# Scattering an expert item's output after the first up block of the next item

## The edit

On TensorE the scatter of item i-1 moves behind the first up block of item i. On VectorE the additions to h of item i-1 move behind the gating product of step 0 of item i. The instructions, their operands and what each waits for stay as they are.

```diff
@@ vector engine, item(i, first)
                 split_item(i, range(6, 8))
+                gate_up(i, 0, 4)
                 if not first:
                     add_item(i - 1)
-                gate_up(i, 0, 4)
                 split_item(i, range(8, 10))
@@ tensor engine, item(i, first)
                 wait(pe, silu_done, i * STEPS)
                 first_gate(i)
+                wait(pe, gated_done, i * STEPS)
+                item_columns(i, 2, bank[1])
                 if not first:
                     scatter(i - 1)
-                wait(pe, gated_done, i * STEPS)
-                item_columns(i, 2, bank[1])
 
                 pe.wait_ge(silu_done, i * STEPS + 1)
                 item_columns(i, 4, bank[0])
                 pe.wait_ge(gated_done, i * STEPS + 1)
                 wait(pe, h_added, 4 * i)
                 item_turn()
```

## The program it belongs to

```python
def swiglu(h, w_gate, w_up, w_down):
    return (jax.nn.silu(h @ w_gate) * (h @ w_up)) @ w_down

def moe_swiglu(h, w_router, w_gate, w_up, w_down):
    ...
    logits = (hf @ w_router).astype(jnp.float32)
    top_v, top_i = lax.top_k(logits, TOP_K)
    gates = jax.nn.softmax(top_v, axis=-1)
    comb = jnp.sum(jax.nn.one_hot(top_i, N_EXPERTS, dtype=jnp.float32) * gates[..., None], axis=1)
    y = jnp.zeros_like(hf)
    for e in range(N_EXPERTS):
        y = y + comb[:, e:e + 1] * swiglu(hf, w_gate[e], w_up[e], w_down[e])
    return y.reshape(bsz, s, d)
```

## The kernel as it stood

| | |
|---|---|
| median of 3 timed runs | 1425.25 us (1425.16 to 1427.28) |
| profiled execution, span | 1424.4 us |
| TensorE matmul busy | 1386.9 us (97%), 6353 instructions |
| TensorE weight load busy | 1145.9 us (80%) |
| VectorE busy | 1119.8 us (79%) |
| ScalarE busy | 934.9 us (66%) |
| chain that ended last | PE 90%, issue 3%, DVE 3%, ACT 3% |
| DMA | 415.32 MB, mean 292 GB/s |

### One profiled run, no edit

How to read it: one execution, slowest core, us unless ns; L and a number is a source line. 1 busy time by engine, 2 the same in 40 slices (tenths; PEclk the granted TensorE clock), 3 DMA queues, 4 the chain that set the end, 5 groups by cost and what they waited for, 6 DMA issues and landing times.

```text
span 1424.4 us, 18098 instructions
## 1 busy us (share of the span) xinstructions
PE 1386.9 (97%) x6353; PEld 1145.9 (80%) x6353; DVE 1119.8 (79%) x956; ACT 934.9 (66%) x863; POOL 1.5 (0%) x7
## 2 busy tenths in 40 slices
PE   7999999999889999999999999999999999999997
PEld 6888888888678887888888788788878878887885
DVE  4655444579677889888888988888898888889885
ACT  5653444559566777677677767767676776768673
POOL 0000000000000000000000000000000000000000
PEclk9999999999879999999999999999999999999999
DMA  8535555250167898999999899989999998999992
GB/s 315 200 143 202 196 202 193 106 190 1 76 241 268 342 371 331 355 375 354 351 355 370 332 358 370 343 348 364 373 338 350 375 347 335 376 363 344 346 366 95
DMA packets 58208, 415.32 MB, mean 292 GB/s; under 512 B 6465, under 2 KB 6721, under 8 KB 8130
## 3 DMA queue, kind: packets, MB, share of 16 engines
q1 hardware_dynamic: 57600, 413.08, 76.0%
q10 hardware_dynamic: 578, 1.84, 0.4%
HBM read 413.84 MB, written 1.05 MB: 291 GB/s over the span
## 4 chain that ended last, share of the span: by engine, by line
PE 90%; issue 3%; DVE 3%; ACT 3%; DMA 0%; DVEq 0%; SPq 0%; ACTq 0%
PE bank L951 26%; PE bank L949 26%; PE bank L950 26%; PE bank L1193 3%; PE bank L967 3%; PE bank L1292 2%; ACT w_hi L292 1%; DVE xT_lo L882 1%; DVE w_lo L573 1%; DVE xT_lo L864 1%; PE bank L1318 1%; PE bank L1306 1%; PE bank L1321 1%; PE bank L1309 0%; DMA h<-x_in_dram 0%
## 5 line engine op out<-in xcount | busy, mean ns | idle before, releaser
L919 DVE TENSOR_TENSOR w_lo<-raw,w_hi 128x2048 fp32r<-128x2048 f32 x192 | 428.2, 2285 | 35.6 <-ACT w_hi L532 35.6
L949 PE MATMUL bank<-w_hi,xT_hi 128*128 128x512 f32 (+1 forms) x1148 | 450.3, 392 | 0.0
L951 PE MATMUL bank<-w_hi,xT_lo 128*128 128x512 f32 (+1 forms) x1148 | 444.7, 387 | 0.0
L950 PE MATMUL bank<-w_lo,xT_hi 128*128 128x512 f32 (+1 forms) x1148 | 443.5, 386 | 0.0
L573 DVE TENSOR_TENSOR w_lo<-raw,w_hi 128x2048 fp32r<-128x2048 f32 x144 | 322.8, 2286 | 36.2 <-ACT w_hi L292 36.2
L532 ACT ACTIVATE w_hi<-raw 128x2048 fp32r<-128x2048 f32 x192 | 349.9, 1917 | 0.0
L292 ACT ACTIVATE w_hi<-raw 128x2048 fp32r<-128x2048 f32 x144 | 269.2, 1933 | 19.9 <-PE bank L951 11.6
L951 PEld LDWEIGHTS bank<-w_hi,xT_lo 128*128 128x128 f32 x1148 | 215.6, 188 | 44.9
L950 PEld LDWEIGHTS bank<-w_lo,xT_hi 128*128 128x128 f32 x1148 | 216.0, 188 | 41.9
L949 PEld LDWEIGHTS bank<-w_hi,xT_hi 128*128 128x128 f32 x1148 | 215.7, 188 | 41.4
L949 PE MATMUL bank<-w_hi,hT_hi 128*128 128x512 f32 x528 | 206.1, 390 | 0.0
(11 more groups left out here) (208 smaller groups left out, 938.4 us busy)
## 6 DMA issues: line engine op xcount, KB each, us to landing
raw<-experts_dram SPq DMA_DIRECT2D x336, 1024.0 KB, 6.9
raw<-trunk_dram SPq DMA_DIRECT2D x55, 1024.0 KB, 4.9
h<-x_in_dram SPq DMA_DIRECT2D x2, 512.0 KB, 4.6
out_dram<-raw SPq DMA_DIRECT2D x4, 256.0 KB, 2.1
raw<-bands_dram ACTq DMA_DIRECT2D x1, 768.0 KB, 9.7
raw<-w_spatial_dram ACTq DMA_DIRECT2D x1, 512.0 KB, 3.8
raw<-norm_final_dram SPq DMA_DIRECT2D x1, 512.0 KB, 3.4
raw<-w_pool_dram ACTq DMA_DIRECT2D x1, 256.0 KB, 9.2
```

The lines of the kernel that those rows point to most:

```text
L919: dve.tensor_tensor(w_lo[:, s, :], raw_at(m % RING), w_hi[:, s, :].bitcast(F32), ALU.subtract).then_inc(lo_split, 1)
L949: pe.matmul(dst, a_hi, b_hi, start=first, stop=False)
L950: pe.matmul(dst, a_hi, b_lo, start=False, stop=False)
L951: return pe.matmul(dst, a_lo, b_hi, start=False, stop=last)
```

## Expected

TensorE was taken to set the pace, with VectorE's additions limiting the gain: seven turns of 0.82 us make 5.7 us, and 1425.25 - 5.7 = 1419.5 us, range 1417.5 to 1422.3.

## On the chip

New time over old: 0.9955, so close to no change.

| | before | after |
|---|---|---|
| median of the timed runs | 1425.91 us (1425.16 to 1427.28, 4 runs) | 1419.31 us (1419.19 to 1421.57, 4 runs) |
| profiled execution, span | 1424.4 us | 1417.7 us |
| TensorE matmul busy | 1386.9 us (97%) | 1384.2 us (98%) |
| VectorE busy | 1119.8 us (79%) | 1119.5 us (79%) |
| ScalarE's splits at line 292 waiting for TensorE, 540 to 1300 us | 9.4 us | 1.5 us |

The ratio is 0.9955, with a 95% interval of 0.9943 to 0.9967: 6.6 us faster. The forecast was 1419.5 us.

What follows compares the result with a forecast made beforehand.

Steps and rivals of the forecast that it cites:

- TensorE sets the pace, so that a gap on it is worth its length: Expert part: TensorE sets the pace; closing the scatter's gap of 1.02 us at the load gives 0.9 us per turn.
- the up block's weights are ready and nothing new is waited for there: Between first gate and scatter: 24 matmuls of the first up block can run, unit 3 being split at 675.97; nothing added.
- product and additions end at the same time in either order: On VectorE, busy without a gap: reordered, product and additions together still end at about 689.08.
- the transposes of the gated block, which wait for the last addition to h, would take back 0.05 to 0.1 us of each 0.9: TensorE arrives there at about 689.05, additions end about 689.08: slack used up, a turn gives 0.8 to 0.85 us.
- The rival, additions that end 1.5 us later than reckoned and 4 us lost: TensorE waits at the transposes every turn, 7 x 0.6 = 4 us lost, 1429.5 us; chance of slower 0.04.

## Looking back

### Why the prediction was right, and where its sum was off

**The main cause.** The kernel became faster because TensorE no longer stands still for 0.9 us in each of the seven turns between expert items. Before, its scatter waited there for the weighted rest, which VectorE finished some 1 us too late (677.29 against 676.32): TensorE's weight loads, which come every 0.23 us, had a gap of 1.02 us, and the profile counts 7.4 us in seven such waits. After, the first up block runs in that place, and the rest is written 4.5 us before the scatter loads (676.11 against 680.61). An item went from 123.80 to 122.88 us, and 7 x 0.92 = 6.4 us, of 6.7 us by which the spans differ (1424.4 and 1417.7) and 6.6 us by which the medians do (1425.91 and 1419.31). The other 0.2 to 0.3 us lie ahead of the first turn, where nothing was changed, and their cause stays open: the second item's gather starts at 538.57 instead of 538.81.

It is shown from two sides. With the scatter moved on TensorE and VectorE's order left as it was, the kernel took 1420.02 us; with the scatter left in its place and the rest written ahead of one weight split on VectorE, it took 1419.58 us; the kernel before took 1426.43 us beside them. Two unlike edits that have only the closed gap in common give the same 122.9 us for an item.

**That TensorE sets the pace, so that a gap on it is worth its length: right.** Its matmuls are busy for 1386.9 of 1424.4 us, and in the expert part its loads have only one other wait, of 2.2 us in seven turns. 0.9 us at the gap became 0.92 us in the length of an item. VectorE (79% busy) took the difference out of its slack: its waits at line 910 for the upper part of the transposed block, which ScalarE writes, fell from 36.1 to 30.7 us, which is 0.9 us for each of the six items in that stretch.

**That the up block's weights are ready and nothing new is waited for there: right.** Its first load follows the first gate block after one ordinary step of 0.23 us.

**That product and additions end at the same time in either order: right.** With the scatter moved, they ended 26.47 us after the start of the turn's gather with the product first (687.90 - 661.43) and 26.48 us with the additions first (688.43 - 661.95). With only this exchange, and the scatter in its old place, the kernel took 1426.71 us beside 1426.43 us. VectorE is busy without a gap from the rests of the gathered values to the additions, so an exchange inside that stretch moves no end of it. For the measured time, this half of the change does nothing that the runs can show.

**That the transposes of the gated block, which wait for the last addition to h, would take back 0.05 to 0.1 us of each 0.9: wrong, and this is why 5.7 us was forecast and 6.4 us came from the turns.** The step put the load of the transposes beside the end of the additions and took a late load for lost time. The load was indeed 0.1 us late in the turn shown (687.96 against 687.86), and the profile lists 0.6 us of such waits in four turns. But the next block's load came 0.56 us after the moment at which the late one was due, as it did before. A load runs ahead of its matmul, and that lead covers a small delay: the matmul of the late load began at 688.09, one step of 0.23 us after 687.86, on time. With the scatter moved and VectorE's old order the load was 0.17 us late, and an item still took 122.9 us. When the delay was made 2.3 us, the stream behind it moved by 2.14 us: about 0.2 us of a late load is free here. The Trainium skill, "TensorE: Matmul & The Clock Gate", section "Architectural detail: the array is 16× 32×32, not 1× 128×128", says that TensorE's queue can pull weight loads ahead of matmuls in flight. The traces agree: in the steady stream each load here stands one step of 0.23 us ahead of its matmul.

**That the time came within 0.2 us of the forecast (1419.31 against 1419.5) is in part luck.** The gain was 6.6 us and not 5.7. The sum started from 1425.25 us, the median of three runs; with the fourth the median before is 1425.91 us, 0.7 us higher, and this covers most of the gain that the sum left out.

**The rival, additions that end 1.5 us later than reckoned and 4 us lost: did not happen, and a larger delay cost more than its way of reckoning gives.** The additions ended at 687.90, 0.04 us past the moment at which the transposes' load was due. But this is an edge: with one weight split of 2.28 us put ahead of them, the kernel took 1443.31 us instead of 1419.31. The transposes were then 2.3 us late, for which the rival's reckoning, the delay less the gap, gives 7 x (2.3 - 0.9) = 9.8 us lost against the kernel before; 16.9 us were (1443.31 against 1426.43). What a delay of 1.5 us costs was not run. In the profile of that kernel 14.9 us are the waits, and 6.4 us go with four stretches of 3.4 us at 1.2 instead of 2.4 GHz that follow them.

### What to carry to other kernels

When one engine sets the pace and stands still for a late operand in every round, put a block that is ready in the place of the one that waits; the gain is the gap between its issues (here 0.9 us) times the rounds. The same gain may lie on the other side of the semaphore: here, writing the operand ahead of one split on VectorE did as much as moving 8 matmuls behind 24. Then look up what waits next, for the work that was moved back (here the additions to h) has a deadline of its own, and missing it by 2.3 us cost far more than the gap did.

### What was not expected of the hardware

- A weight load that came 0.1 to 0.2 us late cost no matmul time; of a delay of 2.3 us, 2.14 us arrived in the stream behind it.
- In the kernel with the additions made late, TensorE's loads stood still for 2.3 us once in 125 us (its matmuls for 1.9 us). It kept the granted clock of 2.4 GHz after the first two such waits and after the last. After the four between, the clock fell to 1.2 GHz for 3.4 us, at 1.0, 0.6, 0.3 and 0.0 us behind the end of the wait. Each fall cost 1.6 us. Waits of 0.9 us, seven times in the kernel before, were followed by no fall (granted clock 1.00 from 540 to 1300 us). The Trainium skill, "TensorE: Matmul & The Clock Gate", section "HAM oscillation — how this bites in real kernels", tells of a kernel whose waits for data, of some 3 to 5 us, bring the lower clock back each time. The trace agrees that such a wait can cost more than its length, with 1.6 us on top of 2.1 us; here waits of 2.3 us were enough, in four turns of seven.
